# Scores of the new tokens: four 32-column matmuls side by side, or four full-width ones summed

**Profiler page.** The page is one execution under the profiler, slowest core; times in us unless marked ns, Lnnn a source line. Parts: engine busy times, 40 slices in busy tenths (PEclk is TensorE's granted clock), DMA queues, the critical chain, the costliest instruction groups (busy, mean ns, idle before and its releaser), DMA issues. The chain is left out here.

```text
span 1752.5 us, 29730 instructions
## 1 busy us (share of the span) xinstructions
PE 1713.9 (98%) x11935; PEld 1640.9 (94%) x11935; DVE 1101.3 (63%) x2075; ACT 829.1 (47%) x1375; POOL 292.4 (17%) x572
## 2 busy tenths in 40 slices
PE   7999999999999999999999999999997999999998
PEld 6999999999988999999999888999997999999998
DVE  5967665766666766757576676665436545464654
ACT  5555545564663443524345244544444545544543
POOL 1201110111232231322223212021111000000000
PEclk9999999999999999999999999999998999999999
DMA  6545554565574665756657545456567545564533
GB/s 184 173 146 184 176 176 147 177 190 168 185 226 156 200 223 165 223 171 191 225 164 232 165 157 166 121 189 211 164 205 245 176 129 173 162 187 133 174 109 111
DMA packets 244233, 309.27 MB, mean 176 GB/s; under 512 B 14008, under 2 KB 219600, under 8 KB 244096
## 3 DMA queue, kind: packets, MB, share of 16 engines
q1 hardware_dynamic: 214352, 215.32, 40.1%
q0 software_dynamic: 29200, 91.23, 15.2%
q10 hardware_dynamic: 544, 0.82, 0.2%
HBM read 260.53 MB, written 46.79 MB: 175 GB/s over the span
## 5 line engine op out<-in xcount | busy, mean ns | idle before, releaser
L157 DVE TENSOR_TENSOR w_lo<-raw,w_hi 128x1024 fp32r<-128x1024 f32 x400 | 486.0, 1221 | 341.4 <-ACT w_hi L152 339.5
L152 ACT ACTIVATE w_hi<-raw 128x1024 fp32r<-128x1024 f32 x400 | 414.2, 1055 | 131.3 <-PE acc L179 107.1
L177 PE MATMUL acc<-xg_hi,w_hi 128*128 128x304 f32 x1024 | 316.7, 309 | 2.3 <-issue 1.6
L179 PE MATMUL acc<-xg_hi,w_lo 128*128 128x304 f32 x1024 | 309.6, 302 | 0.0
L178 PE MATMUL acc<-xg_lo,w_hi 128*128 128x304 f32 x1024 | 309.5, 302 | 0.0
L104 POOL TENSOR_TENSOR cell<-cell 1x1 f32<-1x1 f32 x158 | 68.2, 432 | 1173.7 <-DVE xc_lo L889 306.2
L177 PEld LDWEIGHTS acc<-xg_hi,w_hi 128*128 128x128 f32 x1024 | 193.6, 189 | 5.3 <-issue 1.8
L178 PEld LDWEIGHTS acc<-xg_lo,w_hi 128*128 128x128 f32 x1024 | 194.2, 190 | 0.8
L179 PEld LDWEIGHTS acc<-xg_hi,w_lo 128*128 128x128 f32 x1024 | 193.8, 189 | 0.0
L177 PE MATMUL acc<-xb_hi,w_hi 128*128 128x288 f32 x512 | 156.8, 306 | 10.4 <-DVE xb_lo L2558 9.4
L177 PE MATMUL acc<-xk_hi,w_hi 128*128 128x304 f32 x512 | 157.7, 308 | 3.7 <-DVE xk_lo L2020 3.7
(11 more groups left out here) (543 smaller groups left out, 3698.4 us busy)
## 6 DMA issues: line engine op xcount, KB each, us to landing
raw<-in_a_w_in SPq DMA_DIRECT2D x128, 512.0 KB, 4.0
raw<-in_a_w_out SPq DMA_DIRECT2D x64, 512.0 KB, 4.5
raw<-in_w_kvf SPq DMA_DIRECT2D x64, 512.0 KB, 4.7
raw<-in_b_w_in SPq DMA_DIRECT2D x64, 512.0 KB, 4.5
raw<-in_b_w_out SPq DMA_DIRECT2D x32, 512.0 KB, 3.5
raw<-in_a_wq SPq DMA_DIRECT2D x16, 512.0 KB, 4.0
raw<-in_a_wk SPq DMA_DIRECT2D x16, 512.0 KB, 3.6
raw<-in_a_wv SPq DMA_DIRECT2D x16, 512.0 KB, 4.2
```

The costliest lines, as they stand in the source:

```text
L152: act.activation(w_hi[:, s, :, :], raw[:, s, :, :], ACT.Copy).then_inc(hi_made, 1)
L157: dve.tensor_tensor(w_lo[:, s, :, :], raw[:, s, :, :], w_hi[:, s, :, :].bitcast(F32), ALU.subtract).then_inc(lo_made, 1)
L177: pe.matmul(acc[b][:, 0:width], wh, x_hi[:, k0 + k, :], start=st, stop=False)
L179: mm = pe.matmul(acc[b][:, 0:width], wl, x_hi[:, k0 + k, :], start=False, stop=last and k == 3)
```

**Starting point.**

- time, median of 3 runs: 1754.97 us (1754.34 to 1759.2)
- the profiled execution: 1754.34 us, its span 1752.5 us
- TensorE matmul (PE) busy: 1713.9 us, 98%
- TensorE weight load (PEld) busy: 1640.9 us, 94%
- VectorE (DVE) busy: 1101.3 us, 63%
- ScalarE (ACT) busy: 829.1 us, 47%
- GpSimd (POOL) busy: 292.4 us, 17%
- DMA: 309.27 MB, mean 176 GB/s

**Computes.**

```python
def fox_attend(q, f_q, q_pos, k, v, f_k, k_pos):
    s = jnp.einsum('bqhd,bkhd->bhqk', q, k).astype(jnp.float32) * (B_HEAD_DIM ** -0.5)
    s = s + jnp.transpose(f_q, (0, 2, 1))[..., :, None] - jnp.transpose(f_k, (0, 2, 1))[..., None, :]
    s = jnp.where(k_pos[None, :] <= q_pos[:, None], s, -jnp.inf)
    p = jax.nn.softmax(s, axis=-1)
    return jnp.einsum('bhqk,bkhd->bqhd', p.astype(v.dtype), v)
```

**Patch.** Instead of four matmuls per bank with 32 stationary columns each, placed at column groups 0, 32, 64 and 96 of the array and writing 32 rows of the bank, four matmuls with 128 stationary columns each are summed into all 128 rows of the bank. Columns x * 128 to x * 128 + 127 of `q_new2` hold the queries of head x at their place (x * 32) and zeros elsewhere, so three quarters of the rows receive zeros from each matmul. The forget sums and the mask now come first in each bank, and the bank of the cached keys is finished before the second bank is taken. The number of matmuls is the same.

```diff
-                    old, new = free_bank(u), free_bank(u + 1)
-
-                    for bank, keys in ((old, KcT[:, :, :]), (new, kT_in[:, :, 256:T])):
-                        for x in range(GRP):
-                            r = x * DEC
-                            pe.matmul(bank[r:r + DEC, 0:keys.shape[-1]], q_new2[:, x * BW:x * BW + DEC], keys[:, x, :],
-                                      start=True, stop=False, tile_position=(0, r))
-                    pe.matmul(old[:, 0:PAST], of_all, F2[:, FC:FC + PAST], start=False, stop=True).then_inc(use_ready, 1)
-                    pe.matmul(new[:, 0:WZ], of_all, F2[:, FN:FN + WZ], start=False, stop=False)
-                    pe.matmul(new[:, 0:WZ], ident_bf[:, :], tri_new[:, :], start=False, stop=True).then_inc(use_ready, 1)
+                    bank = free_bank(u)
+                    pe.matmul(bank[:, 0:PAST], of_all, F2[:, FC:FC + PAST], start=True, stop=False)
+                    for x in range(GRP):
+                        mm = pe.matmul(bank[:, 0:PAST], q_new2[:, x * P:(x + 1) * P], KcT[:, x, :], start=False,
+                                       stop=x == GRP - 1)
+                    mm.then_inc(use_ready, 1)
+                    bank = free_bank(u + 1)
+                    pe.matmul(bank[:, 0:WZ], of_all, F2[:, FN:FN + WZ], start=True, stop=False)
+                    pe.matmul(bank[:, 0:WZ], ident_bf[:, :], tri_new[:, :], start=False, stop=False)
+                    for x in range(GRP):
+                        mm = pe.matmul(bank[:, 0:WZ], q_new2[:, x * P:(x + 1) * P], kT_in[:, x, 256:T], start=False,
+                                       stop=x == GRP - 1)
+                    mm.then_inc(use_ready, 1)
```

**Effect.**

| | before | after |
|---|---|---|
| time, median | 1756.59 us (4 runs, 1754.34 to 1759.2) | 1770.7 us (4 runs, 1767.88 to 1771.78) |
| span of the profiled execution | 1752.5 us | 1766.7 us |

The account below looks back on a forecast made before the run. TensorE, busy for 98% of the span, was taken as the bound. 2.55 plus 0.62 us gave 3.17 us per group, 12.7 us over four, cut to 12.3 us for spared waits: 1767.3 us, between 1763.5 and 1771.5 us.

Parts of the forecast that it names:

- long matmuls: Scores step, cached keys: eight full-width f32 records of 512 columns cost 3.44 us instead of 0.89, 2.55 us more per group.
- The short matmuls: Scores step, 48 columns: eight full-width records cost 0.81 us instead of 0.19 us, 0.62 us more per group.
- The forget sums and the mask are only moved.: Scores step, forget sums and mask: their new place in the order was given no added time.
- the way to no change: TensorE after the step: just-in-time weights mean fewer later waits, delay absorbed, about 1755 us; chance within 0.3% 0.04.
- The deduction of 0.4 us: TensorE's waits for weights: the few tenths can come off, taking the growth from 12.7 to 12.3 us.
- The waiting engines: VectorE behind the scores: still waits for both banks, results wanted a chunk or more later, nothing gained or lost.

**Why the prediction was right.**

The kernel became slower, 1770.7 us against 1756.59 us (ratio 1.0078, 1.0057 to 1.0098), because in the scores of the new tokens four heads no longer share TensorE's array. The step that makes these scores grew from 2.09 to 5.15 us, occurs four times, and the span behind its first occurrence grew by 12.24 us, four times 3.06 us.

- **The cause, long matmuls.** The prediction said that the 32-column matmuls ran beside each other and that full-width ones cannot, so that eight f32 records of 512 columns would go from 0.89 to 3.44 us. They went to 3.46 us. The cause was tested without touching the width: with the four 32-column matmuls all placed at the same 32 columns of the array, so that they had to queue, the eight records took 3.46 us instead of 0.89 us, and the kernel 1767.61 us against 1756.27 us (the median of 19 runs of the kernel before). Narrow weights on a long moving operand are cheap only where several matmuls run at once. Four places gave 3.46 / 0.89 = 3.9 times the rate. In one place the four also write the same 32 rows of the bank, and no run tells the shared array columns from the shared rows. The Trainium skill (TensorEngine Tiling (Array Packing), section "Theoretical Speedup") says up to 4 times for a dimension of at most 32; these runs agree. The Trainium skill (TensorE: Matmul & The Clock Gate, section "Part 3: Packing small matmuls — row/col tiling") measured 2.38 times for three column tiles of 512 moving columns; no run here used three.
- **The short matmuls.** The prediction added 0.62 us per group for the 48 columns, from 0.19 to 0.81 us, by the price of eight full-width matmuls on 32 columns. They took 0.90 us, 0.71 us more. The 0.81 us had been read from a row of eight whose second start comes 0.03 us after the first and the others 0.11 us apart, so it holds seven distances and not eight. Queueing alone is not the cause here: with the narrow matmuls in one place the eight took 0.44 us. At full width the distance is 0.11 us for 32 and for 48 moving columns, so it goes by the stationary side, which points to the weight load.
- **"The forget sums and the mask are only moved."** This step missed. These and the passages between full-width and narrow matmuls took 1.01 us of the step before and 0.79 us after. With the new order alone and the matmuls left narrow, the step has two stretches of narrow matmuls instead of one and took 2.32 us instead of 2.09 us. The kernel then took 1757.64 us against 1756.27 us (ratio 1.0006, 0.9997 to 1.0016), which the times alone do not separate from nothing. The changed kernel has no narrow stretch left. So the new order costs something only while the matmuls stay narrow, and full width gave back about 0.2 us of what it cost.
- **Nothing was absorbed.** The prediction took 0.4 us off for waits that a later TensorE would be spared, and gave as the way to no change that all of it would be absorbed. Neither happened: TensorE's pauses before weight products, from 1380 us on, came to 2.2 us before and 2.1 us after, and the span behind the first step grew by four times the step's growth. The deduction of 0.4 us failed.
- **Where luck came in.** The sum was 3.17 us per group, and 2.57 + 0.71 - 0.22 = 3.06 us were measured. Four times that 0.11 us is 0.44 us too much, and the deduction took 0.4 us off for a reason that did not hold. The forecast growth of 12.3 us is that close to 12.24 us because these errors cancel. Either one alone would have left it within 0.5 us.
- **The waiting engines.** VectorE's waits for the finished scores went from 2.9 to 15.1 us over the four groups and delayed nothing, as forecast: in the changed kernel's first group the step ends at 1401.64 us, and TensorE turns these probabilities no earlier than 1413.01 us.
- **The rest of the difference.** The spans of the two profiles differ by 14.2 us, and 1.96 us of it lie ahead of the first step, where the programs are the same. In the six profiled kernels the first step began between 1394.01 and 1397.17 us, in no relation to what had been changed behind it; with full width for the cached keys alone it began 0.52 us earlier than before. So by the traces the change is worth 12.2 us, while the medians differ by 14.1 us (10 to 17 us). The measured median stood 3.4 us above the predicted 1767.3 us: 1.6 us of that is the kernel before, whose median went from the 1754.97 us of three runs to 1756.59 us with a fourth, and 1.8 us is the growth, 14.1 us against 12.3 us.

**What to carry to other kernels.**

Small matmuls whose stationary side has 32 columns should each get a column group of their own; padding them with zeros to the full width leaves the result as it is and took 3.9 times the time here on 512 moving columns and 4.7 times on 48 (0.90 against 0.19 us). Price such a change start to start, from another row of the same trace with the same type and width: by the moving columns where they are many, by the weight load where they are few, and from distances between starts in the middle of a row, since the first start can lie ahead. Where TensorE is busy without gaps, count every added microsecond in full, as often as the step occurs, and measure it from the step to the end of the span, since the part before it scatters by more than a small effect.

**What the runs showed of the hardware.**

Going back and forth between full-width and column-group matmuls is not free. With two narrow stretches in the step instead of one it took 0.23 us more (2.32 against 2.09 us), with the same matmuls in another order, and with none, its parts other than the products of queries and keys took 0.22 us less than with one. From these two an estimate of the price of a stretch is about 0.2 us; a stretch by itself was not isolated.

For the long f32 matmuls the width of the stationary side made no difference: eight records of 512 moving columns that queue took 3.46 us with 32 stationary columns and 3.46 us with 128, 0.43 us from start to start in both. For 48 moving columns it did: eight records that queue took 0.44 us with 32 stationary columns and 0.90 us with 128.
